# Sample attention: the order of merge-gate pieces and the last score products of a group of batches

**Profiler page.** The page is one execution under the profiler, slowest core; times in us unless marked ns, Lnnn a source line. Parts: engine busy times, 40 slices in busy tenths (PEclk is TensorE's granted clock), DMA queues, the critical chain, the costliest instruction groups (busy, mean ns, idle before and its releaser), DMA issues.

```text
span 1401.1 us, 20515 instructions
## 1 busy us (share of the span) xinstructions
PE 1369.9 (98%) x7816; PEld 652.6 (47%) x7816; DVE 434.6 (31%) x956; ACT 294.4 (21%) x504; POOL 93.3 (7%) x122
## 2 busy tenths in 40 slices
PE   9999999999999999999999999999999999999996
PEld 6667999867775333333333333333333333333332
DVE  0345764854336411131112211221122111221114
ACT  1125531352212211121112111111111111111101
POOL 0031400204000000000000000000000000000000
PEclk9999999999999999999999999999999999999998
DMA  8831340738796999999999999999999999999994
GB/s 295 287 107 54 112 166 11 211 119 271 211 329 269 372 368 426 428 427 428 427 431 427 428 428 431 427 429 428 430 427 429 428 430 427 429 428 430 426 428 162
DMA packets 79327, 477.05 MB, mean 340 GB/s; under 512 B 9686, under 2 KB 38054, under 8 KB 54374
## 3 DMA queue, kind: packets, MB, share of 16 engines
q1 hardware_dynamic: 75028, 465.12, 82.1%
q0 software_dynamic: 2288, 9.51, 1.9%
q10 hardware_dynamic: 1954, 1.63, 0.4%
HBM read 471.81 MB, written 8.59 MB: 343 GB/s over the span
## 4 chain that ended last, share of the span: by engine, by line
PE 87%; DMA 10%; DVE 2%; ACT 1%; issue 0%; SPq 0%
PE bank L1399 27%; PE bank L1442 14%; DMA big<-in_w_gu 10%; PE bank L1049 4%; PE bank L1335 4%; PE bank L1314 4%; PE bank L811 3%; PE bank L795 2%; PE bank L1216 2%; PE bank L866 2%; PE bank L868 2%; PE bank L874 2%; PE bank L1305 2%; PE bank L1234 2%; PE bank L1428 1%; PE bank L1325 1%
## 5 line engine op out<-in xcount | busy, mean ns | idle before, releaser
L1399 PE MATMUL bank<-big,gates 128*64 128x512 f32 x1536 | 338.6, 594 | 5.0 <-DMA big<-in_w_gu 4.7
L1399 PEld LDWEIGHTS bank<-big,gates 128*64 128x64 f32 x1536 | 107.2, 137 | 217.3 <-issue 203.9
L1442 PE MATMUL bank<-big,gates 128*64 128x512 f32 x768 | 171.4, 595 | 0.0
L2575 DVE TENSOR_SCALAR gates<-bank 128x512 f32<-128x512 f32 x32 | 22.1, 691 | 433.5 <-PE bank L1413 433.5
L1757 ACT ACTIVATE gates<-gates 128x512 f32<-128x512 f32 x32 | 20.2, 630 | 454.4 <-DVE gates L2575 454.4
L1442 PEld LDWEIGHTS bank<-big,gates 128*64 128x64 f32 x768 | 53.0, 137 | 114.1 <-issue 114.1
L1844 POOL TENSOR_TENSOR gates<-gates,nsaT 128x192 f32<-128x192 f32 x64 | 31.4, 511 | 977.3 <-PE bank L1347 859.7
L2599 DVE TENSOR_TENSOR work<-work,bank 128x512 f32<-128x512 f32 x124 | 79.4, 682 | 41.3 <-PE bank L1335 41.3
L2595 DVE TENSOR_TENSOR work<-work,bank 128x256 f32<-128x256 f32 x31 | 13.1, 421 | 195.9 <-PE bank L1338 195.9
L1772 ACT ACTIVATE gates<-bank 128x512 f32<-128x512 f32 x31 | 18.5, 597 | 250.3 <-PE bank L1338 250.3
L1335 PE MATMUL bank<-gates 64*128 64x512 f32 x248 | 70.0, 641 | 0.0
(11 more groups left out here) (427 smaller groups left out, 1619.2 us busy)
## 6 DMA issues: line engine op xcount, KB each, us to landing
big<-in_w_gu SPq DMA_DIRECT2D x96, 2048.0 KB, 22.9
big<-in_w_dn SPq DMA_DIRECT2D x48, 2048.0 KB, 26.2
front_rows<-in_w_gu SPq DMA_DIRECT2D x16, 2048.0 KB, 23.6
front_cols<-in_w_gu SPq DMA_DIRECT2D x15, 2048.0 KB, 21.7
front_cols<-in_w_dn SPq DMA_DIRECT2D x8, 2048.0 KB, 26.4
front_rows<-in_w_dn SPq DMA_DIRECT2D x8, 2048.0 KB, 28.8
big<-in_w_in SPq DMA_DIRECT2D x5, 2048.0 KB, 8.5
big<-in_cache_cmp_kv SPq DMA_DIRECT2D x64, 128.0 KB, 2.6
```

What stands on the lines that cost most here:

```text
L1399: last = pe.matmul(psum[2 + n][half * CAP:(half + 1) * CAP, :], xe[:, k % 4, (k // 4) * CAP:(k // 4 + 1) * CAP], weights_gu(slot, k % 2, c ...
L1442: last = pe.matmul(psum[5][half * CAP:(half + 1) * CAP, :], act_T[:, k % 4, (k // 4) * CAP:(k // 4 + 1) * CAP], ring_dn[slot][:, k % 4, ha ...
```

**Timings so far.**

| | us |
|---|---|
| median of three runs (1402.53 to 1403.5) | 1402.99 |
| the profiled execution | 1402.8 |
| its span, first to last instruction | 1401.1 |
| TensorE busy | 1369.9 (98%) |
| VectorE busy | 434.6 (31%) |
| ScalarE busy | 294.4 (21%) |
| GpSimd busy | 93.3 (7%) |
| mean DMA rate over the span | 340 GB/s |

**Computes.**

```
mix = (sigmoid(ga) * (nsa_o @ w_pa) + sigmoid(gb) * (hg_o @ w_pb)) @ w_o
h   = LN1(alpha * x + mix)
y   = LN2(alpha * h + MoE(h))      # top 4 of 32 experts
```

**Patch.** Of the two gate pieces that stand behind the third score products of a group, the first is moved ahead of them, behind the same_group product. Nothing else is changed: the same instructions, waits, banks and loads, in the other engines' unchanged order.

```
                 pe.matmul(psum[0][:, 256:256 + NCS], C("same_group"), ...).then_inc(cc_step, 1)
+                gate_group(8 + 4 * s)
                 score(pe, s, 2)
-                gate_group(8 + 4 * s)
                 gate_group(9 + 4 * s)
```

**Estimate beforehand.** TensorE was taken to bound the kernel, with 87% of the chain of waits. First group 1.06 us plus second group 1.56 us (0.99 softmax, 0.57 load) gave 2.62 us slower: 1405.5 us, range 1403.6 to 1406.8.

**After the run.** New time over old: 1.0022, so close to no change.

The changed kernel takes 1405.53 us (median of 16 executions, 1404.55 to 1406.87) against 1402.52 us for the kernel before, run beside it (16, 1401.64 to 1404.09). The ratio is 1.0022, 95% interval 1.0015 to 1.0028: slower by about 3 us. The interval excludes a difference of zero; a bound of 0.2% lies inside it.

The account below looks back on a forecast made before the run.

Parts of the forecast that it names:

- The wait for the last keys goes: Ahead of each group's third scores: TensorE's 0.71 us wait vanishes; the first group's piece starts 0.28 us behind the same_group product.
- Scores late by nearly a piece, a serial softmax behind: In both groups the softmax outlasts the one piece left: copy of piece 9 +1.06 us, of piece 13 +0.99.
- The load: Second group: piece 12's weights land 9.0 us after issue, so it starts 0.57 us late.
- It reaches the end one for one: A microsecond lost in the sample stage is a microsecond at the kernel's end; rival, the delay is swallowed, 5%.
- The sum: Both groups' losses together: 1.06 + 1.56 = 2.62 us, giving 1405.5 us, 0.18% slower.
- The new holes are 1 us with work on both sides, so I expect 1.00.: TensorE's clock stays at its upper level over the new holes; rival, it falls, up to 12 us, 1418, 2%.

Follow-up runs that it names:

- E1: Against the kernel before, only piece 8 moved ahead of the third scores (first group); 1403.98 us against 1402.98, ratio 1.0008.
- E2: Against the kernel before, only piece 12 moved ahead of the third scores (second group); 1404.61 us against 1402.98, ratio 1.0013.
- E3: The change, with the load of pieces 12 and 13 issued ahead of the last two window loads; 1404.76 us against 1402.98 before.
- E8: Against the kernel before, four of eight products of pieces 8 and 12 ahead of the third scores, their load early; 1401.62 us against 1402.93.
- E11: Against the kernel before, both gate pieces ahead of the third scores in each group, load early; 1415.87 us against 1402.92.
- E5: The change again, unaltered, against the kernel before; 1405.43 us against 1402.93, ratio 1.0019.
- E6: The change, with TensorE's holes around the probability transposes filled by products that nobody reads; 1405.82 us against 1402.93 before.
- E7: The change, with ScalarE's copy of pieces 8 and 12 put ahead of its wait for the maxima; 1405.14 us against 1402.93 before.
- E10: Against the kernel before, six of eight products of pieces 8 and 12 ahead of the third scores, load early; 1402.94 us against 1402.92.
- E4: Against the kernel before, four of eight products of pieces 8 and 12 ahead of the third scores, load unmoved; 1401.78 us against 1402.98.
- E9: Against the kernel before, two of eight products of pieces 8 and 12 ahead of the third scores, load early; 1402.06 us against 1402.92.
- E12: Against the kernel before, two products ahead of a group's first scores, two ahead of the third, four behind, load early; 1400.82 us against 1402.92.

**Why the prediction was right, step by step.**

*The wait for the last keys goes.* Shown: the piece starts 0.17 us behind the same_group product; I took 0.28.

*Scores late by nearly a piece, a serial softmax behind.* Scores at 4.20 us behind the same_group product, ScalarE sees them 1.13 us later as in the earlier trace rows, the exponential comes 3.51 us behind VectorE's first addition (332.93 to 336.44; I had 3.56 from the earlier trace rows). The copy of piece 9 is late by 11.10 - 10.09 = 1.01 us; I had 1.06. E1 alone: +1.0 us. The holes, 0.88 and 0.67 us, are where I put them, released by what I named.

*The load.* It lands 9.0 us behind its issue, and piece 12 starts 0.63 us later than piece 8 does; I had 0.57. E2: +1.6 us; E3 takes the 0.65 away. By the Trainium skill, "DMA: Bandwidth & Descriptors", section "Anatomy of one DMA", such a transfer would take an estimated 4.4 us. The traces disagree where other loads are in flight: E3's, issued at 344.57, with two window loads issued ahead of it and GpSimd's row loads beside it, landed after 7.3 us, E8's after 8.8. E11's, issued at 350.56 when the row loads were there, landed after 5.2. So some 4 of the 9.0 us come from the other transfers in flight, as the prediction argued; whether it is the two window loads, as it said, was not tried.

*It reaches the end one for one.* The chain of the change has the same four waits for weights in the experts' loop as the earlier trace rows, and yet the end moved with the sample stage, +3.8 us of span in the profiles. The experiments' traces agree. From the first product of the sample attention (L1123 in the kernel before) to the first of the merge (L1216) the kernel before takes 66.84 us; E1, E2, E3, E5, E6, E7, E10 and E11 take 0.98, 1.88, 1.97, 2.71, 2.79, 2.04, 0.10 and 12.37 us more, E4, E8, E9 and E12 0.74, 1.44, 1.17 and 2.13 less. Each lies within 0.6 us of its difference of medians.

*The sum.* Forecast 2.6; E1 and E2 add to 2.6, E5 gives 2.5, the sixteen executions of each kernel 3.0. Forecast 1405.5, measured 1405.53. The agreement to 0.03 us is luck: the forecast started from a median of 1402.99, sixteen executions gave 1402.52, and a start 0.47 too high made up for a sum 0.4 too small. The prediction also held that below 0.2% a difference cannot be told from none; with an interval of 0.07% to either side, as here, the forecast 0.18% would have been told from none too.

*Where a step failed.* "The new holes are 1 us with work on both sides, so I expect 1.00." In the profiled execution the clock fell in the second group, at 1.40 us, not the 12 us that I gave as the bound, since it came back after 3.4 us. It fell there in one of the five profiles with those holes in the second group (the change, E2, E3, E5, E7). How often it does, and whether it is the 0.4 us between 2.6 and 3.0, stays open: the mean clock of an execution does not say where it fell (13 of the change's sixteen executions have 0.996, but of E5's eleven, the same kernel, only 4), and E6 did not bring the time down.

**What to carry to other kernels.**

Filler work has two places at a wait: ahead of the instruction that waits, where it is worth no more than the wait, and behind it, where it covers what the waiting instruction starts. Before moving some ahead, measure the margin on the other side (here the 1.9 us that ScalarE idled for TensorE): moved work pays up to the wait it fills, is neutral until that margin is used up, and costs its own length from there. And whatever is asked for earlier has its loads asked for earlier too; those loads then share their time with other transfers, so look at which of these is waited for next.

**What the runs showed of the hardware that was not expected.**

TensorE's clock went to its lower level behind a stretch without any wait over 0.9 us: 1.40 us of work in 3.0, all of it transposes (the change's second group). In E2, E3 and E5 the same transposes with waits of the same length (0.89 and 0.75 to 0.76 us) kept 1.00; why it fell in one and not in the others is open. Behind 4.97 us without work it fell in both groups of the profile of E11, and there all four executions show the same mean, 0.992. A fall lasted 3 to 7 us, and the three in the sample attention cost 1.4 us (the change) and 0.9 and 1.7 us (E11).

A load on one queue slowed those on another. The last of GpSimd's row loads, 128 KB, took 5.0 to 5.2 us from issue to landing in the five kernels where SP's early megabyte was in flight (E3, E8, E9, E10, E12), and 2.2 to 3.8 us in the nine others.
